# The matrices of the expert spread written by scalar_tensor_tensor instead of tensor_scalar on VectorE

## The chip, the cores and the metric

The kernel runs on one core of one Trainium2 chip. The metric is the device time of one execution in microseconds. An execution in the profile has a span, from the first to the last instruction that the profiler saw; the time of an execution is a little longer than its span.

## What is computed

The reference is two networks one after the other, each of two layers, on 256 tokens of width 1024 (in the first network 256 context tokens run beside them in the first layer). The part that the change touches is the expert layer of the first network. For each token it picks 16 experts in each of 8 heads out of 128 x 128 = 16384 by two keys, and weights them:

```
e = i1 * N_KEYS + i2
g = jax.nn.softmax(sc.astype(jnp.float32), axis=-1).astype(hb.dtype)
a = jax.nn.gelu(jnp.einsum('nhkd,nd->nhk', u_tab[e], hb)) * g
return jnp.einsum('nhk,nhkd->nd', a, v_tab[e])
```

The kernel doesn't gather experts. It computes the activation of all 16384 experts for every token, multiplies by a dense matrix of weights that is zero where an expert wasn't picked, and multiplies the result by the whole table v. The dense weights of one token are a 128 x 128 matrix (first key by second key), and it is made from the token's 128 picks (8 heads x 16) as a product of two one-hot matrices: row r of the one has the weight g at the column of pick r's first key, row r of the other a one at the column of its second key.

## The kernel before

It is written engine by engine, with semaphores for all that passes between engines. The expert layer is the function `peer` (line 1306), called at the end of each of the two layers of `first_layer` (line 1906): in the first for 512 tokens (`tw` is 512), in the second for 256.

Its first part runs over 72 weight tiles of 1 MB: 8 of the query projection, then 64 of the table u. Each goes through a chain. SyncE loads it (`fetch`); ScalarE copies it rounded to the upper half `w_hi` (`split_hi`, line 1601); GpSimd subtracts to get the lower half `w_lo` (`split_lo`, line 1490, one TENSOR_TENSOR of 128x2048); TensorE multiplies it with the upper and lower halves of the tokens (`score`, through `products_of`, line 113), which is 48 matmuls a tile; ScalarE evacuates the two banks with the activation function.

Beside the first tiles VectorE chooses the experts (`choose`). When the picks have been transposed (`turn` on TensorE, `take_choice` on ScalarE), the tile `choice` holds on its 128 partitions the picks and, token by token in its columns, the first key, the second key and the weight. From then on each step of the loop over tiles, a tile and what goes with it, carries a piece of the spread: two groups of 8 tokens a step in the first layer (`per_step`), one group a step in the second. For a group of 8 tokens,

- VectorE writes 8 pairs of 128x128 matrices, `first` and `second` (both are called pr_hot in the profile), lines 1742 and 1743. They have two slots, so group g waits until TensorE has multiplied group g - 2 (line 1739). The 64 groups of the first layer and the 32 of the second are one loop each, with nothing else in VectorE's queue between them.
- TensorE multiplies each pair (`spread`, line 1538, 16 matmuls of 128x128 a group), after the tile's 48 matmuls and in the same queue. It waits for the whole group (`hots_made`).
- ScalarE copies the two banks to `buf` (`take_spread`, line 1644), and then goes on to the next tile's upper half, which releases GpSimd's next subtraction.
- Every 8 groups SyncE stores `buf` to `dense_weights` in HBM (`keep_choice`, line 1439). After the last store it waits for it (line 1442), then loads the first weighted tiles and, a few tiles on, the columns for modulation weights (`fetch_ada`, lines 1430 and 1431), for which TensorE waits at line 542.

The second part of `peer` multiplies scores and weights and combines with the table v (`combine`); there VectorE writes the lower halves (line 1758).

`K.iota` is a 128x128 tile whose rows are 0 to 127, `K.ones` a 128x128 tile of ones; both are loaded once, at the start of the program. Other instructions of the same form that the profile has, and that the text comes to, are those of the depthwise convolution (line 1827) and of the gated delta layer of the second network (lines 2149 to 2151 and 2454).

Of the kernel before, what the change touches and what calls it, by code (L numbers as in the profile page):

```python
# [9 lines left out]
ALU = mybir.AluOpType  # L10
# [4 lines left out]
P = 128  # L15
# [587 lines left out]
class ModulationBeside:  # L603
# [3 lines left out]
    first, chunks = 4, 6  # L607
# [698 lines left out]
def peer(K, l, hT, x, t0, held):  # L1306
# [41 lines left out]
    with ExitStack() as mem:  # L1348
        def sb(name, shape, dt=F32, scope=mem):
            return scope.enter_context(nc.sbuf_tensor(f"pr_{name}{l}", shape, dt))  # L1350
# [24 lines left out]
        choice = sb("choice", [P, 3, tw], scope=middle)  # L1375
        first = sb("hot1", [P, 2, G, P], scope=middle)
        second = sb("hot2", [P, 2, G, P], scope=middle)
# [20 lines left out]
        with stage(K, *names) as \  # L1398
# [286 lines left out]
            def _(dve):  # L1685
# [51 lines left out]
                for g in range(n_groups):  # L1737
                    if g >= 2:
                        dve.wait_ge(paired, 2 * g - 2)
                    for i in range(G):  # L1740
                        t = g * G + i
                        dve.tensor_scalar(first[:, g % 2, i, :], K.iota[:, :], choice[:, 0, t:t + 1], choice[:, 2, t:t + 1], ALU.is_equal, ALU.mult)  # L1742
                        last = dve.tensor_scalar(second[:, g % 2, i, :], K.iota[:, :], choice[:, 1, t:t + 1], None, ALU.is_equal)  # L1743
                    last.then_inc(hots_made, 1)

                def multiply(m):
# [21 lines left out]
                for o in range(outs):  # L1768
                    t, c = divmod(o, 2)
# [1278 lines left out]
```

## Time and profile before

| | |
|---|---|
| median of 3 runs | 4700.74 us (4698.8 to 4704.47) |
| the profiled execution | 4705.08 us, span 4703.2 us |
| TensorE matmuls | 4222.9 us busy, 90% of the span |
| TensorE weight loads (beside them) | 3638.5 us, 77% |
| VectorE | 2582.7 us, 55% |
| ScalarE | 1673.0 us, 36% |
| GpSimd | 944.0 us, 20% |
| line 1742, VectorE | 768 instructions, 453.0 us busy, mean 590 ns |
| line 1743, VectorE | 768 instructions, 298.6 us busy, mean 389 ns |
| line 1490, GpSimd | 142 instructions, 670.1 us busy, mean 4720 ns |

The busy time of an engine is the time in which one of its instructions runs, waiting for another engine's access included. Instructions of VectorE that follow one another overlap at their edges, so the distance between two starts is shorter than a duration. A wait is idle time of an engine, put down to the instruction that ended it. In the order of time a row gives the start in us from the start of the span, the duration, the engine, the line, the operation and its tiles.

### The profile page before, as it was taken

To read this page: it belongs to the slowest core of one execution; us is meant where nothing else is said; L and a number is where in the kernel's file an instruction comes from. 1 tells how busy PE (TensorE), PEld (TensorE's weight loads), DVE (VectorE), ACT (ScalarE), POOL (GpSimd) and SP (SyncE) were. 2 spreads that over 40 slices of the span, in tenths; PEclk is the share of its full clock that TensorE was granted. 3 is DMA by queue.
4 is the path that set the end of the run, shared out by engine and by line. 5 is a ranking of instruction groups with operands and counts; after the bars stand their busy time and mean duration, and the time that the engine had idled before them with its cause. 6 is when DMAs were issued, how large, how long until landed. Compare 5 with 4: busy or idle time off the path is not lost. (4 is left out here: it accounts for less than half of the span.)

```text
span 4703.2 us, 62636 instructions
## 1 busy us (share of the span) xinstructions
PE 4222.9 (90%) x25474; PEld 3638.5 (77%) x25474; DVE 2582.7 (55%) x4988; ACT 1673.0 (36%) x2106; POOL 944.0 (20%) x234
## 2 busy tenths in 40 slices
PE   4899989999999999999779789989995986988798
PEld 3876468888887888888668689977885886977687
DVE  3635358877750344444474489914664644644564
ACT  2333033333333322222235244434442523533443
POOL 1322024333333000000143365551000040000000
PEclk8999999999999999999889899999997988989899
DMA  5421124455558655555333455677885303643254
GB/s 205 161 91 56 70 87 130 134 180 179 179 179 311 224 190 190 196 197 195 106 109 118 161 175 195 238 239 256 286 290 140 124 1 95 193 156 111 95 175 139
DMA packets 453616, 770.80 MB, mean 164 GB/s; under 512 B 20269, under 2 KB 324621, under 8 KB 433073
## 3 DMA queue, kind: packets, MB, share of 16 engines
q1 hardware_dynamic: 452690, 764.69, 49.0%
q8 instruction: 202, 3.31, 0.3%
q10 hardware_dynamic: 640, 2.11, 0.1%
q14 instruction: 84, 0.69, 0.0%
HBM read 663.35 MB, written 103.38 MB: 163 GB/s over the span
## 5 line engine op out<-in xcount | busy, mean ns | idle before, releaser
L1490 POOL TENSOR_TENSOR pr_wlo<-pr_w,pr_whi 128x2048 fp32r<-128x2048 f32 x142 | 670.1, 4720 | 1033.0 <-ACT pr_whi L1601 1032.8
L113 PE MATMUL bank<-hThi_l,pr_whi 128*128 128x512 f32 (+1 forms) x2304 | 791.9, 344 | 39.1 <-POOL pr_wlo L1490 29.1
L113 PE MATMUL bank<-hThi_l,pr_wlo 128*128 128x512 f32 (+1 forms) x2304 | 780.9, 339 | 0.0
L113 PE MATMUL bank<-hTlo_l,pr_whi 128*128 128x512 f32 (+1 forms) x2304 | 780.8, 339 | 0.0
L113 PE MATMUL bank<-pr_whi,pr_ahi 128*128 128x512 f32 x1536 | 599.7, 390 | 7.1 <-DVE pr_alo L1765 7.1
L1601 ACT ACTIVATE pr_whi<-pr_w 128x2048 fp32r<-128x2048 f32 x270 | 515.7, 1910 | 252.6 <-DMA pr_w<-peer_v_in 236.3
L113 PE MATMUL bank<-pr_whi,pr_alo 128*128 128x512 f32 x1536 | 598.7, 390 | 0.0
L113 PE MATMUL bank<-pr_wlo,pr_ahi 128*128 128x512 f32 x1536 | 598.7, 390 | 0.0
L113 PEld LDWEIGHTS bank<-hThi_l,pr_whi 128*128 128x128 f32 x2304 | 443.0, 192 | 90.1 <-POOL pr_wlo L1490 33.5
L1742 DVE TENSOR_SCALAR pr_hot<-iota,pr_choice 128x128 f32<-128x128 f32 x768 | 453.0, 590 | 107.1 <-PE bank L1538 93.4
L113 PEld LDWEIGHTS bank<-hThi_l,pr_wlo 128*128 128x128 f32 x2304 | 442.5, 192 | 45.4
L113 PEld LDWEIGHTS bank<-hTlo_l,pr_whi 128*128 128x128 f32 x2304 | 442.8, 192 | 43.5
L1758 DVE TENSOR_TENSOR pr_wlo<-pr_w,pr_whi 128x2048 fp32r<-128x2048 f32 x128 | 292.5, 2285 | 262.4 <-ACT pr_whi L1601 262.4
L1751 DVE TENSOR_TENSOR pr_a<-pr_gs,pr_g 128x1024 f32<-128x1024 f32 (+1 forms) x128 | 122.8, 959 | 558.0 <-DMA pr_g<-dense_weights 558.0
L1616 ACT ACTIVATE pr_s<-bank 128x512 f32<-128x512 f32 (+1 forms) x256 | 125.4, 491 | 708.9 <-PE bank L113 696.2
L113 PEld LDWEIGHTS bank<-pr_whi,pr_ahi 128*128 128x128 f32 x1536 | 288.8, 188 | 70.2 <-DVE pr_wlo L1758 8.7
L113 PEld LDWEIGHTS bank<-pr_whi,pr_alo 128*128 128x128 f32 x1536 | 288.7, 188 | 60.0
L113 PEld LDWEIGHTS bank<-pr_wlo,pr_ahi 128*128 128x128 f32 x1536 | 288.9, 188 | 59.3
L1743 DVE TENSOR_SCALAR pr_hot<-iota,pr_choice 128x128 f32<-128x128 f32 x768 | 298.6, 389 | 0.0
L1659 ACT ACTIVATE pr_ahi<-pr_a 128x1024 fp32r<-128x1024 f32 (+1 forms) x128 | 108.4, 847 | 445.3 <-PE bank L113 242.1
L229 POOL TENSOR_TENSOR wlo<-wring,whi 128x2048 fp32r<-128x2048 f32 (+1 forms) x16 | 75.3, 4712 | 933.1 <-ACT whi L224 933.1
L113 PE MATMUL bank<-hThi_l,mx_whi 128*128 128x512 f32 (+1 forms) x512 | 191.0, 373 | 48.2 <-POOL mx_wlo L799 34.5
(512 smaller groups left out, 8104.5 us busy)
## 6 DMA issues: line engine op xcount, KB each, us to landing
pr_w<-peer_u_in SPq DMA_DIRECT2D x128, 1024.0 KB, 5.7
pr_w<-peer_v_in SPq DMA_DIRECT2D x128, 1024.0 KB, 5.0
dense_weights<-pr_buf SPq DMA_DIRECT2D x12, 4096.0 KB, 16.7
gu_w<-ffn_w_up_in SPq DMA_DIRECT2D x88, 512.0 KB, 4.8
mx_w<-w_in_in SPq DMA_DIRECT2D x32, 1024.0 KB, 5.1
expert_scores<-pr_s SPq DMA_DIRECT2D x64, 512.0 KB, 6.8
pr_gs<-expert_scores SPq DMA_DIRECT2D x64, 512.0 KB, 5.9
pr_g<-dense_weights SPq DMA_DIRECT2D x64, 512.0 KB, 7.1
```

The lines of the kernel that those rows point to most:

```text
L113: ins = pe.matmul(psum, a, b, start=first and i == 0, stop=last and i == len(terms) - 1)
L229: dve.tensor_tensor(halves[1][:, n % 2, :, 0:cw], wt[:, n % ring, :, 0:cw], halves[0][:, n % 2, :, 0:cw].bitcast(F32), ALU.subtract).then_ ...
L1490: pool.tensor_tensor(w_lo[:, n % ring, :, :], wt[:, n % ring, :, :], w_hi[:, s, :, :].bitcast(F32), ALU.subtract).then_inc(lo_ready, 1)
L1601: act.activation(w_hi[:, n % slots, :, :], wt[:, n % ring, :, :], ACT.Copy).then_inc(hi_ready, 1)
L1616: act.activation(act_s[:, m % 3, j, :], K.ps[i % 4][:, 0:tw], ACT.Gelu_apprx_tanh).then_inc(freed, 1)
L1659: act.activation(a2[0][:, m % aslots, :, :], a[:, m % aslots, :, :], ACT.Copy).then_inc(a_hi, 1)
L1742: dve.tensor_scalar(first[:, g % 2, i, :], K.iota[:, :], choice[:, 0, t:t + 1], choice[:, 2, t:t + 1], ALU.is_equal, ALU.mult)
L1743: last = dve.tensor_scalar(second[:, g % 2, i, :], K.iota[:, :], choice[:, 1, t:t + 1], None, ALU.is_equal)
L1751: dve.tensor_tensor(a[:, m % aslots, :, :].rearrange("p e (b t) -> p e b t", t=64), gs[:, m % 3, :, :].rearrange("p e (b t) -> p e b t", t ...
L1758: dve.tensor_tensor(w_lo[:, n % ring, :, :], wt[:, n % ring, :, :], w_hi[:, n % slots, :, :].bitcast(F32), ALU.subtract).then_inc(v_lo, 1)
```

## The change

Both instructions of a pair are written in the form that takes two tensors and one scalar. The first was (iota == key1) * weight with the key and the weight as scalars, one per partition; now the weight is the second tensor, a column of `choice` repeated 128 times. The second was (iota == key2); now it is (iota == key2) * 1, with the tile of ones as the second tensor. The values written are the same. The order and number of the instructions, the semaphores and the other engines are as before, and GpSimd goes on writing the lower halves in this part.

```
                     for i in range(G):
                         t = g * G + i
-                        dve.tensor_scalar(first[:, g % 2, i, :], K.iota[:, :], choice[:, 0, t:t + 1], choice[:, 2, t:t + 1], ALU.is_equal, ALU.mult)
-                        last = dve.tensor_scalar(second[:, g % 2, i, :], K.iota[:, :], choice[:, 1, t:t + 1], None, ALU.is_equal)
+                        dve.scalar_tensor_tensor(out=first[:, g % 2, i, :], in0=K.iota[:, :], scalar=choice[:, 0, t:t + 1],
+                                                 in1=choice[:, 2, t:t + 1].broadcast_to([P, P]), op0=ALU.is_equal, op1=ALU.mult)
+                        last = dve.scalar_tensor_tensor(out=second[:, g % 2, i, :], in0=K.iota[:, :], scalar=choice[:, 1, t:t + 1],
+                                                        in1=K.ones[:, :], op0=ALU.is_equal, op1=ALU.mult)
                     last.then_inc(hots_made, 1)
```

## Rows read from the trace of the kernel before

**Rows 1.** Busy time by stretch: length, PE, PEld, DVE, ACT, POOL, clock, DMA
```profile
900.00:1390.00 490.00, 487.73 (x2646) 421.73 (x2646) 373.01 (x1024) 182.06 (x235) 158.82 (x34) 1.00 0.48 167
2816.00:3075.00 259.00, 245.68 (x2047) 244.26 (x2046) 252.66 (x512) 120.35 (x161) 148.99 (x32) 0.99 0.62 212
```

**Rows 2.** Waits, 2810 to 3080 us: in total, times, longest
```profile
PE bank L1538 <- DVE pr_hot L1743: 13.3, 7, 3.3
```

**Rows 3.** Waits, 900 to 1400 us
```profile
DVE pr_hot L1742 <- PE bank L1538: 92.7, 31, 3.3
```

**Rows 4.** Order of time, VectorE in the first layer's spread: start, duration
```profile
1006.39 0.28 DVE L1743 TENSOR_SCALAR pr_hot<-iota,pr_choice 128x128 f32<-128x128 f32 x1
1009.62 0.35 DVE L1742 TENSOR_SCALAR pr_hot<-iota,pr_choice 128x128 f32<-128x128 f32 x1 [2.96 <-PE bank L1538]
```

**Rows 5.** Order of time, TensorE's spreads of the same steps
```profile
1007.63 3.85 PE L1538 MATMUL bank<-pr_hot 128*128 128x128 f32 x32
...
1022.23 3.85 PE L1538 MATMUL bank<-pr_hot 128*128 128x128 f32 x32
```

**Rows 6.** Order of time, VectorE in the second layer's spread
```profile
2926.29 4.68 DVE L1743 TENSOR_SCALAR pr_hot<-iota,pr_choice 128x128 f32<-128x128 f32 x1
2930.90 0.33 DVE L1742 TENSOR_SCALAR pr_hot<-iota,pr_choice 128x128 f32<-128x128 f32 x1
...
2931.35 0.34 DVE L1742 TENSOR_SCALAR pr_hot<-iota,pr_choice 128x128 f32<-128x128 f32 x1
```

**Rows 7.** Order of time, GpSimd in the second layer's spread
```profile
2941.30 4.75 POOL L1490 TENSOR_TENSOR pr_wlo<-pr_w,pr_whi 128x2048 fp32r<-128x2048 f32 x1 [2.83 <-ACT pr_whi L1601]
2948.84 4.58 POOL L1490 TENSOR_TENSOR pr_wlo<-pr_w,pr_whi 128x2048 fp32r<-128x2048 f32 x1 [2.79 <-ACT pr_whi L1601]
2958.31 4.68 POOL L1490 TENSOR_TENSOR pr_wlo<-pr_w,pr_whi 128x2048 fp32r<-128x2048 f32 x1 [4.90 <-ACT pr_whi L1601]
```

**Rows 8.** Instructions by line: ns min/median/max of two lines; three groups with busy us, mean
```profile
L1742 DVE TENSOR_SCALAR pr_hot<-iota,pr_choice x768: 330/341/4769, 906.1 to 3069.1; 128x128 f32<-128x128 f32 x192
L1743 DVE TENSOR_SCALAR pr_hot<-iota,pr_choice x768: 268/280/4698, 907.4 to 3069.4; 128x128 f32<-128x128 f32 x192
...
L2454 DVE SCALAR_TENSOR_TENSOR gl_qkv<-gl_padded,gl_w,gl_qkv 128x256 f32<-128x256 f32 x72 | 34.9, 485 | 2.6
L1176 DVE SCALAR_TENSOR_TENSOR mx_wts<-bank,small,mx_mask 128x256 f32<-128x256 f32 x48 | 20.2, 476 | 9.9 <-PE bank L947 9.6
L2813 DVE TENSOR_SCALAR gu_cv<-gu_gp,gu_cw 128x256 f32<-128x256 f32 x44 | 15.3, 349 | 5.5 <-ACT gu_gp L2774 5.5
```

**Rows 9.** Order of time, VectorE in the gated delta layer
```profile
3773.88 0.34 DVE L2151 SCALAR_TENSOR_TENSOR gd_att<-bank,gd_gcs,gl_masks 128x128 f32<-128x128 f32 x1
...
3775.43 0.34 DVE L2151 SCALAR_TENSOR_TENSOR gd_att<-bank,gd_gcs,gl_masks 128x128 f32<-128x128 f32 x1
```

**Rows 10.** Order of time, GpSimd and VectorE in the depthwise convolution
```profile
136.60 4.61 POOL L229 TENSOR_TENSOR wlo<-wring,whi 128x2048 fp32r<-128x2048 f32 x1 [7.46 <-ACT whi L224]
...
136.60 5.15 DVE L1827 SCALAR_TENSOR_TENSOR conv_y_l<-bi_a,bi_w,conv_y_l 128x512 f32<-128x512 f32 x1
```

**Rows 11.** Order of time, VectorE choosing experts, free and beside GpSimd's tile
```profile
770.86 4.42 DVE L1718 TENSOR_TENSOR pr_hot<-pr_half,iota 128x4096 f32<-128x4096 f32 x1
...
789.67 5.88 DVE L1718 TENSOR_TENSOR pr_hot<-pr_half,iota 128x4096 f32<-128x4096 f32 x1
...
786.65 4.62 POOL L1490 TENSOR_TENSOR pr_wlo<-pr_w,pr_whi 128x2048 fp32r<-128x2048 f32 x1 [6.11 <-ACT pr_whi L1601]
```

**Rows 12.** Order of time, second layer's first spread instruction of VectorE, last spread of TensorE
```profile
2816.31 0.35 DVE L1742 TENSOR_SCALAR pr_hot<-iota,pr_choice 128x128 f32<-128x128 f32 x1 [7.40 <-ACT pr_choice L1634]
...
3072.79 1.95 PE L1538 MATMUL bank<-pr_hot 128*128 128x128 f32 x16
```

**Rows 13.** Waits, 3060 to 3130 us, TensorE's and the DMA queue's own
```profile
PE bank L542 <- DMA pr_ada_b<-b_ada_in: 12.8, 1, 12.8
...
SPq L1442 <- DMA dense_weights<-pr_buf: 15.9, 1, 15.9
```

## The prediction

> **What bounds the kernel now.** The busy share of each engine over the whole span says little here, so the first view to read is busy time in two stretches: the ones in which VectorE writes the spread matrices. In the first layer (512 tokens, two groups of eight per step) TensorE is busy 487.73 of 490 us and VectorE 373.01: TensorE is the bound. In the second layer (256 tokens, one group per step) VectorE is busy 252.66 of 259 us and TensorE 245.68: VectorE is the bound [rows 1]. The waits say the same from both sides. In the second layer TensorE's spread matmuls stood 13.3 us, in 7 waits, for VectorE [rows 2]. In the first layer it is VectorE that stood 92.7 us, in 31 waits, for TensorE to free the slots [rows 3].
>
> The order of time shows why. In the first layer VectorE ends a pair of groups by 1006.39 + 0.28 = 1006.67 and idles 2.96 us until 1009.62 [rows 4]; TensorE's spreads start at 1007.63 and 1022.23, a step of 14.60 us [rows 5]. In the second layer one VectorE instruction per step takes 4.68 us instead of 0.28 [rows 6]: it was issued while GpSimd's subtraction of a weight tile was under way, and it ends with it (the tiles on GpSimd take 4.58 to 4.75 us [rows 7]). From its start at 2926.29 the next one starts at 2930.90, so it costs 4.61 us where its own slot is about 0.20 (its 280 ns [rows 8] overlap with the next): **4.41 us lost per GpSimd tile**. A pair of instructions (one token) otherwise takes 2931.35 - 2930.90 = 0.45 us. A step of VectorE is thus 8 x 0.45 + 4.41 = 8.01 us. TensorE alone needs 7.54, the spacing of GpSimd's tiles at 2941.30 and 2948.84; the next spacing is 9.47, a step with a wait for VectorE [rows 7]. Three of 7.54 and one of 9.47 make a mean of 8.02: VectorE's own sum to 0.01.
>
> **The change, part by part.** No instruction moves, none is added, no semaphore changes: 768 pairs of TENSOR_SCALAR become 768 pairs of SCALAR_TENSOR_TENSOR, 512 pairs in the first layer and 256 in the second. The costs are the new instruction's duration and what it does beside GpSimd.
>
> *Duration.* Today the first of a pair takes 341 ns, with two per-partition scalars, and the second 280, with one; their minima are 330 and 268 [rows 8]. The new form has one scalar in both. It exists at this very size: 128x128, one scalar column, first tensor in PSUM. It takes 0.34 us, and seven starts in a row, 3773.88 to 3775.43, are 1.55 / 6 = 0.258 us apart [rows 9]. The one difference is that our first tensor, the ramp iota, lies in SBUF. At 128x256 that makes 485 ns instead of 476 [rows 8], 9 ns more, so the upper end is 0.267 us apart. A pair goes from 0.45 to between 0.516 and 0.534: 0.066 to 0.084 us more. I take the upper half, 0.53 (+0.08), because both inputs are in SBUF as in the 485 ns row.
>
> Here a rule speaks for a larger bill. The rows: a TENSOR_SCALAR grows from 280 to 349 ns between 128 and 256 elements, 0.54 ns per element, and the new form by some 1.06 (340 to 476) [rows 8, 9], so 128 elements cost it 67 ns more. But a second scalar costs the old first instruction 61 ns (341 - 280), which the new one doesn't have; only the second instruction of the pair gets dearer. The Trainium skill, page "VectorE: DVE Perf Modes", section on the TRN2 errata, gives 58 cycles plus elements over the mode's factor at 0.96 GHz, and its tier table gives fp32 tensor_scalar a factor 2 and two-tensor forms 1. By that, an estimate, each instruction grows by 67 ns and the pair by 0.133 us, so the second layer by 256 x 0.133 = 34 us. The traced durations of both forms at 128x128 decide, and say 0.066 to 0.084.
>
> *Beside GpSimd.* What matters more is whether the new form still waits for GpSimd. It does in the trace: in the depthwise convolution one SCALAR_TENSOR_TENSOR with both tensors in SBUF starts at 136.60, where a GpSimd tile of 4.61 us starts, and takes 5.15 us [rows 10], against some 0.76 for its free neighbours (485 ns at 256 elements and 1.06 ns for each of 256 more): 4.4 us lost, the same as now. A repeated column doesn't excuse it: a TENSOR_TENSOR whose inputs are a column and a ramp repeated by stride 0 takes 4.42 us free and 5.88 where it starts at 789.67 beside a GpSimd tile that runs until 786.65 + 4.62 = 791.27: 1.46 us more, for 1.60 that were left of the tile [rows 11]. So I keep 4.41 us per tile.
>
> *First layer: nothing.* Sixteen pairs add 16 x 0.08 = 1.3 us per step, covered by the 2.96 us in which VectorE waits for TensorE. The deadline holds too: the second group of the step then ends at about 1007.9, and its spread starts half a spread after 1007.63, so at about 1009.5 (16 of the 32 matmuls of 3.85 us) [rows 4, 5]. If that cover were gone, 32 steps x 1.3 = 42 us would show.
>
> *Second layer: all of it.* VectorE needs 8 x 0.53 + 4.41 = 8.65 us against TensorE's 7.54, short by 1.11 per step; now it is short by 0.48. Over 31 steps the shortfall is 34.4 against 14.9 us. Of today's 14.9, TensorE shows 13.3 - 3.3 = 10.0 as waits after the first one (3.3 us, the longest of rows 2); the other 4.9 is VectorE's head start and its finish at 3069.4 + 0.28 [rows 8], 3.1 us before the last spread at 3072.79 [rows 12]. Afterwards: 34.4 - 4.9 = 29.5, plus a first wait of 3.3 + 0.6 (eight pairs at 0.08; the start at 2816.31 is set by the choice of experts and doesn't move), is 33.4; less 13.3 is **+20.1 us**. With a pair of 0.516 it is 31.0 - 4.9 + 3.8 - 13.3 = +16.6. I take **+18.5**, about the middle. The waits come in jumps of about 2 us, one per second step, since a group that just misses a GpSimd tile's start ends 4.4 us later; where the jumps fall can shift the end by some 5 us either way: +13 to +23.
>
> Next late is what hangs on the last spread: the store of the last 8 groups, the weighted loads, the modulation weights. They follow it in one queue, so they shift by the same.
>
> The profiled execution took 4705.08 us, for a span of 4703.2, so its own sum is 4723.6. The median of the three runs is 4700.74, 4.3 lower, which gives **4719.2**. A measurement tells about 0.2%, 9.4 us, from no change.
>
> **The rivals.**
> *A. The new form runs beside GpSimd* (faster). If the repeated column and the tile of ones are not fetched through what GpSimd uses, the 4.41 us per tile vanish. VectorE then needs 4.2 us per step, TensorE's 7.54 decides, and all 13.3 us of waits go: 4687.4. The Trainium skill, page "SBUF — State Buffer", section "Who interferes with whom", says that a VectorE instruction with at most one SBUF input outside the two-port modes doesn't contend. For it: nothing in rows 10 has a repeated input in the second place. Against it: the second instruction of every pair reads a whole tile of ones, and one waiting instruction per tile suffices for the full loss. It decides if both forms pass. 0.06.
> *B. The delay is swallowed after the spread.* Soon after, TensorE stands 12.8 us for modulation weights [rows 13]; if these arrived on their own clock, a later TensorE would wait less, and 18.5 - 12.8 = 5.7 would remain: 4706.4. Against it: the queue issues them behind a wait of 15.9 us on the store of the last groups [rows 13], which itself waits for the last spread. The same result comes if both tensors in SBUF are no dearer than today's mean slot. 0.10.
> *C. Both instructions grow* by the 67 ns of the slower rate, because a column read 128 times is as dear as the scalar that it replaces. The pair is 0.585, the shortfall 1.55 per step: 48.0 - 4.9 + 4.4 - 13.3 = +34, 4734.7. This is where the cycles of the Trainium skill's page "VectorE: DVE Perf Modes" would lead. Against it: rows 9. 0.06.
>
> **How the numbers follow.** The forecast, slower by 13 to 23, has 0.78. The range 4709 to 4729 takes in its jumps and some 4 us between chips, and leaves out A, most of B and C: about 0.2. Faster by over 0.2% is A, 0.06; within 0.2% is B, 0.10; slower is the rest, 0.84.
>
> **What would show it.** Right: in the new profile the two lines have minima of 340 to 355 ns and maxima near 4.7 us; in the second layer TensorE's waits for VectorE at the spread sum to 29 to 36 us in about 15 waits of 2 us; in the first layer the step stays 14.6 us and VectorE's waits fall from 92.7 to some 50 us. Wrong: a maximum under 1 us on either line (A decides), a median over 0.4 us (C), spread waits as forecast but a shorter wait for the modulation weights (B), or a step over 14.6 us in the first layer.

## The result, and the profile after

The changed kernel takes 4729.67 us (median of five runs, 4720.6 to 4730.42) where the kernel before takes 4700.74 (five runs, 4697.22 to 4708.52). The ratio is 1.0052, with a 95% interval of 1.0037 to 1.0067: 17 to 32 us slower. The forecast was 4719.2 (18.5 us slower) and its range ended at 4729, 0.7 us short of what was measured. The profiled execution took 4730.02 us for a span of 4728.2, against 4705.08 and 4703.2: 25 us more.

The page's first part for the changed kernel, busy time and share of each engine:

```profile
PE 4226.5 (89%) x25474; PEld 3638.0 (77%) x25474; DVE 2449.2 (52%) x4988; ACT 1672.9 (35%) x2106; POOL 1106.2 (23%) x234
```

VectorE got 133 us *less* busy (2582.7 before), GpSimd 162 us *more* (944.0), although no instruction of GpSimd was touched. The same in two stretches, columns as in [rows 1] (the second stretch runs to 3100, where the spread now ends):

```profile
900.00:1390.00 490.00, 487.74 (x2645) 421.29 (x2645) 278.35 (x1027) 181.64 (x236) 278.97 (x34) 1.00 0.49 168
2816.00:3100.00 284.00, 248.72 (x2063) 245.67 (x2063) 215.85 (x508) 120.97 (x161) 189.68 (x33) 0.98 0.57 196
```

In the second layer VectorE was busy 252.66 of 259 us [rows 1] and is now busy 215.85 of 284: no longer the bound. The lines, as in [rows 8] (ns min/median/max for VectorE; busy us and mean ns for GpSimd):

```profile
L1742 DVE SCALAR_TENSOR_TENSOR pr_hot<-iota,pr_choice x768: 333/343/4761, 908.0 to 3084.3; 128x128 f32<-128x128 f32 x192
L1744 DVE SCALAR_TENSOR_TENSOR pr_hot<-iota,pr_choice,ones x768: 334/344/4703, 909.3 to 3084.5; 128x128 f32<-128x128 f32 x192
...
L1490 POOL TENSOR_TENSOR pr_wlo<-pr_w,pr_whi 128x2048 fp32r<-128x2048 f32 x142 | 832.3, 5862 | 889.8 <-ACT pr_whi L1601 889.8
```

The mean GpSimd tile went from 4720 ns to 5862. And the waits of the second layer (2810 to 3110 us; in total, times, longest):

```profile
DVE pr_hot L1742 <- PE bank L1538: 53.0, 15, 13.9
...
PE bank L113 <- POOL pr_wlo L1490: 37.2, 18, 9.7
```

There is no row any more in which the spread, line 1538, waits for VectorE; before it was 13.3 us [rows 2]. TensorE now waits for the lower halves of the weights, so for GpSimd. The stretch from VectorE's first spread instruction to the end of TensorE's last spread, before and after (columns as in [rows 1]):

```profile
2816.31:3074.74 258.43, 245.11 (x2043) 243.69 (x2042) 252.65 (x512) 119.81 (x159) 148.99 (x32) 0.99 0.62 212
2814.82:3097.12 282.30, 247.02 (x2049) 243.97 (x2048) 217.03 (x512) 119.75 (x159) 189.31 (x32) 0.98 0.57 194
```

It is 23.9 us longer. TensorE stands 35.3 us in it (16 of the 18 waits) instead of 13.3, which is 22.0 of the 23.9; the other 1.9 are matmuls that took longer, 247.02 us busy for 245.11, at a mean granted clock of 0.98 for 0.99. So most of the change of the time lies in these waits.

The order of time shows the new pattern. GpSimd, VectorE and TensorE over two steps of the second layer:

```profile
2877.56 6.73 POOL L1490 TENSOR_TENSOR pr_wlo<-pr_w,pr_whi 128x2048 fp32r<-128x2048 f32 x1 [4.91 <-ACT pr_whi L1601]
2885.09 4.62 POOL L1490 TENSOR_TENSOR pr_wlo<-pr_w,pr_whi 128x2048 fp32r<-128x2048 f32 x1 [0.80 <-ACT pr_whi L1601]
2894.67 6.68 POOL L1490 TENSOR_TENSOR pr_wlo<-pr_w,pr_whi 128x2048 fp32r<-128x2048 f32 x1 [4.96 <-ACT pr_whi L1601]
...
2879.55 0.34 DVE L1744 SCALAR_TENSOR_TENSOR pr_hot<-iota,pr_choice,ones 128x128 f32<-128x128 f32 x1
2882.62 1.82 DVE L1742 SCALAR_TENSOR_TENSOR pr_hot<-iota,pr_choice 128x128 f32<-128x128 f32 x1 [2.73 <-PE bank L1538]
2884.36 0.34 DVE L1744 SCALAR_TENSOR_TENSOR pr_hot<-iota,pr_choice,ones 128x128 f32<-128x128 f32 x1
...
2885.15 4.71 DVE L1742 SCALAR_TENSOR_TENSOR pr_hot<-iota,pr_choice 128x128 f32<-128x128 f32 x1
...
2884.34 0.39 PE L113 MATMUL bank<-hThi_l,pr_whi 128*128 128x256 f32 x1 [1.76 <-POOL pr_wlo L1490]
```

The tile of 2877.56 was issued in the middle of an unbroken row of VectorE. It does not get in: VectorE goes on at full speed until 2879.55 + 0.34 = 2879.89, the tile ends 4.4 us after that, and TensorE stands 1.76 us for it. VectorE's next row begins while the tile runs, and waits for it (1.82 us). The next tile, at 2885.09, gets in at once, and VectorE stands 4.71 us as it used to [rows 6]. The two alternate, and two steps take 2894.67 - 2877.56 = 17.11 us.

The start of the second layer's spread is the extreme. GpSimd's first tile there, the first and the last instruction of VectorE's first unbroken row, and TensorE's spread of the first group and matmul behind the tile:

```profile
2816.66 15.20 POOL L1490 TENSOR_TENSOR pr_wlo<-pr_w,pr_whi 128x2048 fp32r<-128x2048 f32 x1 [2.31 <-ACT pr_whi L1601]
...
2814.82 0.35 DVE L1742 SCALAR_TENSOR_TENSOR pr_hot<-iota,pr_choice 128x128 f32<-128x128 f32 x1 [7.40 <-ACT pr_choice L1634]
...
2827.17 0.34 DVE L1744 SCALAR_TENSOR_TENSOR pr_hot<-iota,pr_choice,ones 128x128 f32<-128x128 f32 x1
...
2820.26 1.95 PE L1538 MATMUL bank<-pr_hot 128*128 128x128 f32 x16
...
2831.91 0.58 PE L113 MATMUL bank<-hThi_l,pr_whi 128*128 128x256 f32 x1 [9.71 <-POOL pr_wlo L1490]
```

Both slots are free, and TensorE has spread the first group (2820.26 + 1.95) before VectorE comes to the third, so three groups are one row of 48 instructions without a gap. The starts are 12.35 / 47 = 0.2628 us apart, 0.5255 a pair. The tile waits 10.6 us for the row's end and TensorE 9.7 us for the tile.

In the first layer each tile but the first takes about 8.57 us and VectorE waits more, but nothing is late:

```profile
1001.30 8.56 POOL L1490 TENSOR_TENSOR pr_wlo<-pr_w,pr_whi 128x2048 fp32r<-128x2048 f32 x1 [6.03 <-ACT pr_whi L1601]
1015.91 8.57 POOL L1490 TENSOR_TENSOR pr_wlo<-pr_w,pr_whi 128x2048 fp32r<-128x2048 f32 x1 [6.04 <-ACT pr_whi L1601]
...
DVE pr_hot L1742 <- PE bank L1538: 185.6, 31, 6.2
```

(The last row is from the waits of 900 to 1400 us, as [rows 3].) The step is 1015.91 - 1001.30 = 14.61 us, against 14.60 before [rows 5].

### The profile page after: what moved, and what is told of

Its sections match the earlier page's. It is cut to its first block and busy times, and to the rows that moved or that the text cites. A ratio compares the mean times of both kernels' runs of the same rounds, so it can differ in the third digit from the quotient of the medians.

```text
span 4728.2 us, 62636 instructions
## 1 busy us (share of the span) xinstructions
PE 4226.5 (89%) x25474; PEld 3638.0 (77%) x25474; DVE 2449.2 (52%) x4988; ACT 1672.9 (35%) x2106; POOL 1106.2 (23%) x234
## 5 line engine op out<-in xcount | busy, mean ns | idle before, releaser
L1490 POOL TENSOR_TENSOR pr_wlo<-pr_w,pr_whi 128x2048 fp32r<-128x2048 f32 x142 | 832.3, 5862 | 889.8 <-ACT pr_whi L1601 889.8
L1742 DVE SCALAR_TENSOR_TENSOR pr_hot<-iota,pr_choice 128x128 f32<-128x128 f32 x768 | 342.1, 445 | 252.4 <-PE bank L1538 238.6
L1744 DVE SCALAR_TENSOR_TENSOR pr_hot<-iota,pr_choice,ones 128x128 f32<-128x128 f32 x768 | 272.6, 355 | 0.0
```

Of the source, the lines that this page charges most:

```text
L1490: pool.tensor_tensor(w_lo[:, n % ring, :, :], wt[:, n % ring, :, :], w_hi[:, s, :, :].bitcast(F32), ALU.subtract).then_inc(lo_ready, 1)
L1742: dve.scalar_tensor_tensor(out=first[:, g % 2, i, :], in0=K.iota[:, :], scalar=choice[:, 0, t:t + 1], in1=choice[:, 2, t:t + 1].broadcast_ ...
L1744: last = dve.scalar_tensor_tensor(out=second[:, g % 2, i, :], in0=K.iota[:, :], scalar=choice[:, 1, t:t + 1], in1=K.ones[:, :], op0=ALU.is ...
```

## The experiments

**The theory** (S in the expectations): an instruction of VectorE with two tensors in SBUF and a GpSimd tile exclude each other. While VectorE issues such instructions back to back, it keeps the access; a gap in the row, or a TENSOR_SCALAR in it, hands it to GpSimd, and then VectorE stands for the tile. **Rivals:** the form as such shuts GpSimd out, whatever the gaps; or only the longer pair costs time. In the short diffs the changed kernel is the old side. "Spread" is the length of the second layer's spread against before, from VectorE's first instruction of it to the end of TensorE's last; the changed kernel has +23.9. Each ratio is against the kernel before as it ran beside that run (4707.31, 4700.64 or 4702.23 us).

**A gap after each pair.**

```
+                        if i < G - 1:
+                            chain(last)
```

> Edit: the changed kernel with a wait of VectorE on its own instruction (a semaphore) behind each pair but the last of a group, so that there is a gap in its row of instructions after every pair. Theory S (an unbroken row of the two-tensor form shuts GpSimd out until the row ends): GpSimd gets in at the next gap, its tiles take 4.6 to 5.2 us again instead of 6.7 (second layer) and 8.6 (first layer), one VectorE instruction per tile takes about 4.7 us, TensorE waits for hots_made and no longer for the lower halves. A pair costs about 0.1 us more by the gap (0.77 apart for 0.75 us in the depthwise convolution, where unbroken rows overlap by 0.09), so a step is 8 x 0.63 + 4.4 = 9.4 us, about 0.85 over the changed kernel's 8.55; less the long first wait: some 15 to 25 us slower than the changed kernel. Rival Q (the flip is only a matter of which of the two came first in each step): GpSimd's tiles stay at 6 us and more in every second step and TensorE goes on waiting for the lower halves.

4754.3 us, ratio 1.0104 (1.0087 to 1.0121); spread +44.4. Its line on GpSimd, and the second layer's waits:

```profile
L1490 POOL TENSOR_TENSOR pr_wlo<-pr_w,pr_whi 128x2048 fp32r<-128x2048 f32 x142 | 665.5, 4687 | 1082.8 <-ACT pr_whi L1601 1082.8
...
PE bank L1538 <- DVE pr_hot L1744: 52.2, 31, 3.9
```

With gaps GpSimd is back at 4687 ns a tile and VectorE is the one that stands, in each of the 31 steps. So the form does not shut GpSimd out; the unbroken row does.

**The new form for the first of a pair alone.**

```
-                        last = dve.scalar_tensor_tensor(out=second[:, g % 2, i, :], in0=K.iota[:, :], scalar=choice[:, 1, t:t + 1],
-                                                        in1=K.ones[:, :], op0=ALU.is_equal, op1=ALU.mult)
+                        last = dve.tensor_scalar(second[:, g % 2, i, :], K.iota[:, :], choice[:, 1, t:t + 1], None, ALU.is_equal)
```

> Edit: only the first instruction of each pair in the new form (weight as a repeated column), the second as before (tensor_scalar). Theory S: the row is broken by every second instruction, GpSimd gets in at once (tiles of 4.6 to 4.8 us), VectorE stands 4.4 us per tile, and since the first instruction's slot grows only from 0.255 to 0.263 us the time is that of the kernel before within 0.1% (256 x 0.008 = 2 us more). Rival Q: GpSimd's tiles reach 6 us and more in the second layer. Rival R (it is the repeated column that shuts GpSimd out): tiles of 6 us and more here, and not in the kernel with only the second instruction changed.

4706.06 us, ratio 1.000 (0.999 to 1.001); spread +0.7. GpSimd's mean tile is 4751 ns:

```profile
PE bank L1538 <- DVE pr_hot L1744: 14.4, 8, 2.6
```

**The new form for the second alone.**

```
-                        dve.scalar_tensor_tensor(out=first[:, g % 2, i, :], in0=K.iota[:, :], scalar=choice[:, 0, t:t + 1],
-                                                 in1=choice[:, 2, t:t + 1].broadcast_to([P, P]), op0=ALU.is_equal, op1=ALU.mult)
+                        dve.tensor_scalar(first[:, g % 2, i, :], K.iota[:, :], choice[:, 0, t:t + 1], choice[:, 2, t:t + 1], ALU.is_equal, ALU.mult)
```

> Edit: only the second instruction of each pair in the new form (times the tile of ones), the first as before (tensor_scalar with two scalars). Theory S: GpSimd gets in at once (4.6 to 4.8 us), VectorE stands 4.4 us per tile, a pair takes 0.255 + 0.263 = 0.518 us, and the time is that which was predicted for the change at this pair: 16 to 19 us over the kernel before, with TensorE's waits of 27 to 33 us at the spread. Rival Q: GpSimd's tiles of 6 us and more, TensorE's waits at the lower halves. Rival R': the tile of ones is what shuts GpSimd out: tiles of 6 us and more here and not in the kernel with only the first changed.

4719.71 us, ratio 1.0034 (1.0021 to 1.0046); spread +16.0.

```profile
L1742 DVE TENSOR_SCALAR pr_hot<-iota,pr_choice x768: 330/341/4733, 905.0 to 3080.3; 128x128 f32<-128x128 f32 x192
L1743 DVE SCALAR_TENSOR_TENSOR pr_hot<-iota,pr_choice,ones x768: 333/344/364, 906.3 to 3080.6; 128x128 f32<-128x128 f32 x192
...
PE bank L1538 <- DVE pr_hot L1743: 29.2, 16, 3.0
```

This is the prediction's picture to the letter (29.2 us in 16 waits, +16): the pair is 0.52 us and a TENSOR_SCALAR stands for each tile (4733 ns). The second instruction of the pair holds the whole price of duration (344 for 280 ns); the first costs the same in both forms (343 and 341).

**The ramp in PSUM**, once for the old form and once for the new. A copy of the ramp is made per layer; then each instruction has at most one tensor in SBUF.

```
+                ramp = K.ps[4][:, 0:P]
+                chain(dve.tensor_copy(ramp, K.iota[:, :]))
...
+                        dve.tensor_scalar(first[:, g % 2, i, :], ramp, choice[:, 0, t:t + 1], choice[:, 2, t:t + 1], ALU.is_equal, ALU.mult)
+                        last = dve.tensor_scalar(second[:, g % 2, i, :], ramp, choice[:, 1, t:t + 1], None, ALU.is_equal)
```

> Edit: both instructions as in the kernel before (tensor_scalar), but the ramp is copied once per layer to a bank of PSUM that is free in this part, and read from there. No tensor is then read from SBUF but the columns of scalars. 
4681.85 us, ratio 0.9951 (0.9933 to 0.9968): faster than both kernels. Spread -17.6; TensorE's spread waits for nobody.

```profile
L1744 DVE TENSOR_SCALAR pr_hot<-bank,pr_choice x768: 397/408/425, 905.2 to 3042.1; 128x128 f32<-128x128 f32 x192
L1745 DVE TENSOR_SCALAR pr_hot<-bank,pr_choice x768: 336/347/365, 905.6 to 3042.4; 128x128 f32<-128x128 f32 x192
...
2882.19 4.59 POOL L1490 TENSOR_TENSOR pr_wlo<-pr_w,pr_whi 128x2048 fp32r<-128x2048 f32 x1 [2.95 <-ACT pr_whi L1601]
2889.73 4.59 POOL L1490 TENSOR_TENSOR pr_wlo<-pr_w,pr_whi 128x2048 fp32r<-128x2048 f32 x1 [2.95 <-ACT pr_whi L1601]
```

A pair is dearer (0.58 us apart), but no maximum is over 425 ns, and the tiles come every 7.54 us, TensorE's own step. Not being in each other's way is worth more than 60 ns an instruction.

The new form with `in0=ramp` (and nothing else changed):

> Edit: both instructions in the new form, as in the changed kernel, but the ramp (first tensor) is read from a bank of PSUM, so that each has one tensor in SBUF, the repeated column or the ones. If it takes two SBUF tensors in one instruction to shut GpSimd out (theory S with that limit): no waits either way, GpSimd's tiles at 4.5 to 4.7 us, VectorE's maximum under 0.5, the time that of the kernel with tensor_scalar from PSUM, 0.4 to 0.5% below the kernel before. Rival: any second tensor in SBUF is enough: GpSimd's tiles of 6 us and more in the second layer and the time of the changed kernel, 0.4 to 0.6% above the kernel before.

4685.25 us, ratio 0.9971 (0.9958 to 0.9983); spread -17.6. The lines, and the stretch 2810 to 3060:

```profile
L1744 DVE SCALAR_TENSOR_TENSOR pr_hot<-bank,pr_choice x768: 334/341/353, 906.1 to 3042.5; 128x128 f32<-128x128 f32 x192
L1746 DVE SCALAR_TENSOR_TENSOR pr_hot<-bank,pr_choice,ones x768: 335/341/348, 906.4 to 3042.8; 128x128 f32<-128x128 f32 x192
...
2810.00:3060.00 250.00, 249.16 (x2113) 248.72 (x2111) 135.38 (x513) 124.24 (x166) 152.75 (x34) 1.00 0.65 226
```

TensorE is busy 249.16 of 250 us. The same form in the same unbroken rows disturbs nobody once one of its two tensors lies in PSUM.

**Which operand shuts GpSimd out.** The scalar as a constant, and TENSOR_TENSOR, which has none; the edit of the second instruction of a pair is the same with the second key.

```
+                        dve.scalar_tensor_tensor(out=first[:, g % 2, i, :], in0=K.iota[:, :], scalar=0.0,
+                                                 in1=choice[:, 0, t:t + 1].broadcast_to([P, P]), op0=ALU.add, op1=ALU.is_equal)
```

> Edit: the new form with two SBUF tensors in both instructions, but with a constant as scalar: (ramp + 0.0) == column of keys repeated. Left out: the multiplication by the weight in the first matrix, so the weights are ones. It asks whether a row shuts GpSimd out by its two SBUF tensors or by these together with a scalar column. Two tensors are enough: GpSimd's tiles wait for the row's end, 7 to 8.5 us in the first layer. The column is needed: GpSimd gets in at once, tiles of 4.6 to 4.8 us in both layers, one VectorE instruction of 4.6 us per tile; with a pair of some 0.41 us (284 ns each, 0.08 overlapped), TensorE in the second layer has hardly a wait.

```
+                        dve.tensor_tensor(first[:, g % 2, i, :], K.iota[:, :], choice[:, 0, t:t + 1].broadcast_to([P, P]), ALU.is_equal)
```

> Edit: both instructions as tensor_tensor: ramp == column of keys repeated; two SBUF tensors, no scalar at all. Left out: the multiplication by the weight in the first matrix, so the weights are ones. In the kernel before, a row of 16 tensor_tensor in the choice of experts let a GpSimd tile in within 0.15 us, so by the theory that the scalar column is needed: tiles of 4.6 to 4.8 us in both layers and one VectorE instruction of 4.6 us per tile. Two tensors are enough: tiles of 6.5 us and more in both layers.

One run each, so their times settle nothing: 4699.05 and 4697.34 us (before beside them 4700.64); spread -3.4 for both. A tile of the first and one of the second layer, with the constant, then with TENSOR_TENSOR:

```profile
1012.15 6.64 POOL L1490 TENSOR_TENSOR pr_wlo<-pr_w,pr_whi 128x2048 fp32r<-128x2048 f32 x1 [7.97 <-ACT pr_whi L1601]
...
2849.22 5.29 POOL L1490 TENSOR_TENSOR pr_wlo<-pr_w,pr_whi 128x2048 fp32r<-128x2048 f32 x1 [2.75 <-ACT pr_whi L1601]
```

```profile
1012.27 6.64 POOL L1490 TENSOR_TENSOR pr_wlo<-pr_w,pr_whi 128x2048 fp32r<-128x2048 f32 x1 [7.97 <-ACT pr_whi L1601]
...
2851.49 5.29 POOL L1490 TENSOR_TENSOR pr_wlo<-pr_w,pr_whi 128x2048 fp32r<-128x2048 f32 x1 [2.75 <-ACT pr_whi L1601]
```

GpSimd is shut out with either, so two tensors in SBUF are enough. That the column of scalars was needed, which I had read from a row of 16 TENSOR_TENSOR at line 1723 into which a tile had got, fell. The tiles are shorter than was expected (7 to 8.5 us, and 6.5 in both layers), because the instructions are shorter (284 and 283 ns for 343) and the rows end sooner.

**A gap at each group's end alone.**

```
                     last.then_inc(hots_made, 1)
+                    dve.wait_ge(hots_made, g + 1)
```

> Edit: the changed kernel with a wait of VectorE for its own last instruction at each group's end, so a row lasts 8 pairs, 4.2 us, at most. Theory S: GpSimd's first tile of the second layer's spread, which waited 10.6 us for the end of two groups, now waits 4.2 at the most and takes under 9 us instead of 15.2; TensorE's first wait for it falls from 9.7 us to under 4; later steps are as in the changed kernel, with 0.1 to 0.2 us more per group. In the first layer the tiles of 8.6 us, which wait for the end of the second group, may fall to 5 to 8.6 at no effect on the time. In sum some 3 to 7 us faster than the changed kernel, that is 17 to 22 us above the kernel before. Rival (the long first wait has another cause): no change in that tile, and a time equal to or above the changed kernel's.

4719.35 us, ratio 1.0044 (1.0028 to 1.0061); spread +18.8, which is 5.0 less than the changed kernel. The tile that took 15.20 us, and TensorE's matmul behind it, now:

```profile
2811.02 6.86 POOL L1490 TENSOR_TENSOR pr_wlo<-pr_w,pr_whi 128x2048 fp32r<-128x2048 f32 x1 [2.31 <-ACT pr_whi L1601]
...
2817.93 0.39 PE L113 MATMUL bank<-hThi_l,pr_whi 128*128 128x256 f32 x1 [1.36 <-POOL pr_wlo L1490]
```

It waits for one group, not for three, and TensorE's wait for it falls from 9.7 to 1.4 us. So the long first row is a part of the loss that the forecast of 18.5 lacks. The 5.0 are not that wait alone, since the later tiles fall into another pattern too.

**Rows of at most six instructions.** In the traces so far some tiles get in within a row and others wait for its end. For each tile I took how long VectorE's row had been running unbroken (since a gap or a stall) when the tile was issued; the younger rows let it in. The last experiment tests that: the kernel of the one above, with

```
+                        if i in (2, 5):
+                            chain(last)
```

> The changed kernel with VectorE's row broken after the third, the sixth and the eighth pair of every group, so that no row is longer than 6 instructions (some 1.6 us). Read from the traces so far: a GpSimd tile that comes when the row on VectorE is younger than 1.77 us is let in at the next instruction (e8: all of 20), one that comes when it is older than 1.85 us waits for the row's end (the changed kernel: all of 46). Theory of the row's age: no tile on GpSimd waits longer than about 0.3 us, so none is over 4.95 us in either layer, VectorE is the one that stands (maxima near 4.7 us), TensorE's waits are for VectorE alone in the second layer. A step is 16 x 0.2627 + 2 x 0.125 + 0.11 + 4.41 = 8.97 us, short by 1.43, so 31 x 1.43 - 4.9 + 3.9 - 13.3 = +30 us over before. Rival, that the phase of the arrival within one instruction decides and not the age of the row: some tiles wait for the end of their row, up to 1.3 us, and are 5.3 to 5.9 us long, and TensorE waits for GpSimd as well.

4729.39 us, ratio 1.0057 (1.0041 to 1.0074); spread +28.8, for an expected +30. The longest tile of both spreads, the second layer's waits, and its spread as a stretch:

```profile
2844.83 4.78 POOL L1490 TENSOR_TENSOR pr_wlo<-pr_w,pr_whi 128x2048 fp32r<-128x2048 f32 x1 [6.37 <-ACT pr_whi L1601]
...
PE bank L1538 <- DVE pr_hot L1744: 31.8, 13, 3.3
...
2812.78:3100.01 287.23, 255.41 (x2049) 252.78 (x2048) 277.22 (x512) 119.92 (x159) 148.07 (x32) 0.96 0.56 191
```

No tile waits over 0.2 us, and the rival, which had the phase within an instruction decide, fell. It is as slow as the changed kernel, with the other engine standing. The sum's +30 implied 43 us of waits for TensorE; 31.8 were measured. Of the 28.8, 18.5 are waits, and 10.3 are matmuls that took longer (255.41 us busy for 245.11, at a mean granted clock of 0.96 for 0.99). The length came out because VectorE sets it: its step is 8.94 us on average, for 8.97 expected.

## Why the prediction was right and wrong

**Duration: right.** Medians of 343 and 344 ns, 0.5255 us a pair (0.516 to 0.534 was given, 0.53 taken). Rival C, with 0.585, fell.

**First layer, nothing: right** in the time (14.61 us a step), wrong in what covers it. VectorE's waits did not fall from 92.7 to 50 us, they rose to 185.6: it no longer stands for the tile (4.4 us a step), and GpSimd waits for its row instead. The cover is now that the tile, late by 4 us, is still done before TensorE asks for it (one wait of 2.3 us from 900 to 1400 us, and the kernel before has the same one). The prediction had not asked whether it would be, so this part of the hit is luck.

**Beside GpSimd: the step that failed.** "What matters more is whether the new form still waits for GpSimd. It does in the trace ... So I keep 4.41 us per tile." The exclusion is there, but VectorE is no longer always the one that waits: GpSimd waits for the row's end, in all tiles of the first layer but one and in every second one of the second. The rows that I rested it on could not show this: there VectorE has long instructions, each behind a gap (about 0.04 us in the convolution's row), not an unbroken row of short ones [rows 10, 11]. That the size survived is due to the exclusion itself. A tile and eight pairs cannot run beside each other, so a step is 8 x 0.5255 + 4.41 = 8.61 us whoever stands, and 17.11 / 2 = 8.56 was measured. The run with the second form alone, in which VectorE does stand, has the same step. So my markers (a wait at line 1538 of 29 to 36 us) pointed at the wrong engine, while the sum was nearly theirs: 35.3 us, at line 113.

**Second layer: the term that was mis-sized** is the first wait. I had 3.3 + 0.6 = 3.9; it was 9.7, because the tile waits for the end of three groups: 5.8 more. The other waits are 35.3 - 9.7 = 25.6, against 27.9 in the forecast's middle (18.5 + 13.3 - 3.9). So the waits grew by 18.5 + 5.8 - 2.3 = 22.0, and the longer matmuls, which the forecast doesn't have, bring the 1.9 that make 23.9. The whole execution is 25 us longer in the profile and 28.9 by the medians; the 1.1 us outside the spread, and what the medians have beyond the profile, are not explained.

**Rival B** fell: TensorE's wait for the modulation weights is 12.5 us (12.8 before [rows 13]), so the delay passed through it unhidden. **Rival A** fell for this kernel, but its price was about right: with one tensor in PSUM the time is 4685.25, 15.4 us below its own before, where A had 13.3. What the Trainium skill says on the page "SBUF — State Buffer", section "Who interferes with whom", is borne out there: one SBUF input outside the two-port modes does not contend (no VectorE instruction over 353 ns, no GpSimd tile of the spreads over 4.63 us), two do.

## What to carry to other kernels

Where VectorE and GpSimd exclude each other, first ask what a step costs if they run one after the other; where that is more than TensorE's own step (7.54 us here), it was the step, whichever of the two stood. Then ask who is shut out, since the waits of everyone behind that engine move with it: a long unbroken row of short VectorE instructions can hold a GpSimd tile back for its whole length. If VectorE has a constant among its two inputs, try it in PSUM; here that freed both engines and took 0.3 to 0.5% off the kernel.

## What the runs showed of the hardware beyond that

How old VectorE's unbroken row of two-tensor instructions is when a GpSimd tile is issued decides who waits (worked out from the order of time; both layers, without tiles that came into a gap or a stall; the wait is the tile's duration less 4.59 us):

| kernel | tiles, row under 1.79 us old: longest wait | tiles, row of 1.84 us and older |
|---|---|---|
| changed | 15: 0.23 us | 47: wait for the row's end, 1.65 to 10.6 us |
| constant scalar | 1: 0.08 us | 61: row's end, 0.69 to 4.49 us |
| gap at the group's end | 23: 0.24 us | 13: row's end, 0.2 to 2.3 us |
| six in a row | 58: 0.19 us | none that old |

Three tiles at 1.79 to 1.80 us waited for the end. The 16 TENSOR_TENSOR of line 1723, 0.34 us apart, let a tile in at 0.45 us; at 1.93 to 1.96 us they let in 20 of the 22 tiles of the eleven traces and shut out two, one of them in the changed kernel. So the boundary near 1.8 us does not hold for every row. Whether time or a number of instructions counts, and what in the chip does, stays open; it was not tried.

A column of scalars has a price of its own, in both forms and with the ramp in either place: 343 against 284 ns for one (new form), 341 against 280 for a second one [rows 8], 408 against 347 with the ramp in PSUM, so about 60 ns each. With TENSOR_SCALAR the second column comes with a second operation; that this costs nothing itself is shown for the two-tensor forms alone (284 ns with two operations and a constant, 283 with one operation).
